# RWKV-7 decoder layer: a scratch layout that joins pairs of tensors by chunk, and another order of VectorE and ScalarE work in the recurrence

### What is the reference?

```python
def rwkv7_recurrence(r, w, k, v, a, b):      # 8 heads of 64
    def step(state, inp):
        r_t, w_t, k_t, v_t, a_t, b_t = inp
        sa = jnp.einsum('bhvk,bhk->bhv', state, a_t)
        state = (state * w_t[:, :, None, :] + sa[..., None] * b_t[:, :, None, :]
                 + v_t[..., None] * k_t[:, :, None, :])
        y_t = jnp.einsum('bhvk,bhk->bhv', state, r_t)
        return state, y_t
...
# in rwkv7_group, behind the recurrence:
    mean = jnp.mean(y, axis=-1, keepdims=True)
    var = jnp.mean(jnp.square(y - mean), axis=-1, keepdims=True)
    y = ((y - mean) * lax.rsqrt(var + GN_EPS) * f(ln_x_w).reshape(RWKV_HEADS, HEAD_DIM)
         + f(ln_x_b).reshape(RWKV_HEADS, HEAD_DIM))
    bonus = jnp.sum(r_h * k_mod * f(r_k), axis=-1, keepdims=True) * v_h
    return (y + bonus).reshape(bsz, t_len, RWKV_WIDTH) * g
```

### What does the change do?

The six scratch tensors become three, `ar`, `bg` and `bk`, of shape (block, 128, 4, chunk, 2, 128 tokens), so that the two tensors of a pair lie side by side in a chunk. Stores write runs of 128 tokens; a/r and bonus/gate are loaded with one transfer instead of two. The identity, the two masks and the two norm parameters are loaded by the recurrence itself at its start, no longer at the end of the first stage. On ScalarE the square root of the variance moves from ahead of `take_u(1)` to behind the copy `x21`. On VectorE the transpose and the first two gaps move ahead of the first mask; the order was mask 0, gap 0, advance 0, transpose, mask 1, gap 1.

```diff
--- before.py
+++ after.py
@@ -306,6 +306,14 @@
 
         FREE = [ptr[:, 0, :], ptr[:, 1, :]]
 
+        def kind(key, b, m):
+
+            return scr[key][b][:, :, :, m, :].rearrange("p j g t -> p (j g) t")
+
+        def tokens(v):
+
+            return v.rearrange("p j (g t) -> p (j g) t", t=SC)
+
         with nc.Block() as block:
             @block.sync
             def _(sp):
@@ -322,9 +330,9 @@
 
                 def store_rk(b):
                     sp.wait_ge(s_rt, ONE + b + 1)
-                    sp.dma_start(scr["r"][:, :, bass.ds(b * TB, TB)], um[:, R0:R0 + PAIRS, :]).then_inc(s_rst, 16)
+                    sp.dma_start(kind("ar", b, 1), tokens(um[:, R0:R0 + PAIRS, :])).then_inc(s_rst, 16)
                     sp.wait_ge(s_kt, ONE + b + 1)
-                    sp.dma_start(scr["k"][:, :, bass.ds(b * TB, TB)], um[:, K0:K0 + PAIRS, :]).then_inc(s_kst, 16)
+                    sp.dma_start(kind("bk", b, 1), tokens(um[:, K0:K0 + PAIRS, :])).then_inc(s_kst, 16)
 
                 def store_ab(b):
 
@@ -394,22 +402,16 @@
                 sp.wait_ge(s_tr, ONE + BLOCKS * KT)
                 sp.wait_ge(s_btst, ONE + 16)
                 sp.wait_ge(s_kst, ONE + 16)
-                for m, key in enumerate(("b", "k")):
-                    for c in range(2):
-                        sp.dma_start(scr["first_bk"][:, :, 2 * c + m, :], scr[key][:, :, c * L:c * L + L]).then_inc(s_head, 16)
+                for c in range(2):
+                    for m in range(2):
+                        sp.dma_start(scr["first_bk"][:, :, 2 * c + m, :], scr["bk"][0][:, :, 0, m, c * L:c * L + L]).then_inc(s_head, 16)
                 sp.wait_ge(s_atst, ONE + 16)
                 sp.wait_ge(s_rst, ONE + 16)
-                for m, key in enumerate(("a_", "r")):
-                    sp.dma_start(scr["first_ar"][:, :, m, :], scr[key][:, :, 0:SC]).then_inc(s_head, 16)
-                for key in ("ident", "strict", "causal"):
-                    sp.dma_start(scr["first_" + key][:, :], const_view(a, key)).then_inc(s_head, 16)
-                with nc.allow_non_contiguous_dma(reason="per-feature parameters, once"):
-                    for key, name in (("lnw", "ln_x_w"), ("lnb", "ln_x_b")):
-                        sp.dma_start(scr["first_" + key][:, :], a[name][0].rearrange("(t p) -> p t", p=P)).then_inc(s_head, 16)
+                sp.dma_start(scr["first_ar"][:, :, :, :].rearrange("p j m t -> p j (m t)"), scr["ar"][0][:, :, 0].rearrange("p j m t -> p j (m t)")).then_inc(s_head, 16)
                 store_rk(BLOCKS - 1)
                 store_ab(BLOCKS - 1)
                 store_top(SOLVED - 1)
-                sp.wait_ge(s_head, ONE + 16 * 11)
+                sp.wait_ge(s_head, ONE + 80)
                 sp.wait_ge(s_below, ONE + 16 * SOLVED)
                 sp.wait_ge(s_ist, ONE + 16 * SOLVED)
                 for s in (s_gst, s_rst, s_kst, s_bst, s_atst, s_btst):
@@ -510,8 +512,8 @@
                         act.wait_ge(s_halo, ONE + b * PAIRS + x + 1)
                         nc.scalar.activation(pin[:, x, HALO:HALO + TB], ppr[f % 2][:, :], ACT.Copy).then_inc(s_prf, 1)
 
-                def store(key, src, b, done):
-                    act.dma_start(scr[key][:, :, bass.ds(b * TB, TB)], src).then_inc(done, 16)
+                def store(key, m, src, b, done):
+                    act.dma_start(kind(key, b, m), tokens(src)).then_inc(done, 16)
 
                 def decay_lora(b):
                     act.wait_ge(s_um, ONE + b * SHIFTED + LORA + 1)
@@ -536,7 +538,7 @@
                     act.wait_ge(s_pst, ONE + b * 16)
                     nc.scalar.activation(gate[:, :, :], pm[:, :, :], ACT.Copy).then_inc(s_gr, 1)
                     act.wait_ge(s_gr, ONE + b + 1)
-                    store("g", gate[:, :, :], b, s_gst)
+                    store("bg", 1, gate[:, :, :], b, s_gst)
 
                 def pool_out(b, r, banks):
                     act.wait_ge(s_plm, ONE + b * 2 + r + 1)
@@ -666,12 +668,12 @@
                         if f == 15:
                             v_rows(b)
                             act.wait_ge(s_bo, ONE + b + 1)
-                            store("bonus", tmp[:, :, :], b, s_bst)
+                            store("bg", 0, tmp[:, :, :], b, s_bst)
                             act.wait_ge(s_bt, ONE + b + 1)
-                            store("b", alpha[:, :, :], b, s_btst)
+                            store("bk", 0, alpha[:, :, :], b, s_btst)
                         if f == 16:
                             act.wait_ge(s_at, ONE + b + 1)
-                            store("a_", dec[:, :, :], b, s_atst)
+                            store("ar", 0, dec[:, :, :], b, s_atst)
                 read_ab(BLOCKS - 1)
                 pool_out(BLOCKS - 1, 0, [pm[:, 2, :], pm[:, 3, :]])
                 pool_out(BLOCKS - 1, 1, [pm[:, 0, :], pm[:, 1, :]])
@@ -1041,11 +1043,11 @@
         y2 = sb("squares", [P, HEADS, H])
         stat = several("stat", 2, [P, 4, HEADS])
         geps = sb("geps", [P, 1])
-        ident = scr["first_ident"]
-        strict = scr["first_strict"]
-        causal = scr["first_causal"]
-        lnw = scr["first_lnw"]
-        lnb = scr["first_lnb"]
+        ident = sb("ident", [P, P])
+        strict = sb("strict", [P, L])
+        causal = sb("causal", [P, L])
+        lnw = sb("lnw", [P, PAIRS])
+        lnb = sb("lnb", [P, PAIRS])
         bank = scr["bank"]
 
         def w_raw(k):
@@ -1201,9 +1203,13 @@
                         for h in range(2):
                             sp.dma_start(xd[n % 2][quad(c, h), :, :], lower[k, g, 1, c, h]).then_inc(s_xl[n % 2], 16)
 
+                def rows(v):
+
+                    return v[:, :, :, :].rearrange("p j m t -> p j (m t)")
+
                 def group(key, n):
 
-                    return scr[key][:, :, n * SC:(n + 1) * SC]
+                    return scr[key][n // BATCH][:, :, n % BATCH].rearrange("p j m t -> p j (m t)")
 
                 vrow = scr["vT"].rearrange("(n c s) x -> n s c x", c=2, s=L)
 
@@ -1213,21 +1219,24 @@
                         n = i + 2
                         if n == 0:
 
-                            sp.sem_inc(s_in[0], 96)
-                            sp.sem_inc(s_par, 80)
+                            sp.sem_inc(s_in[0], 80)
+                            for dst, key in ((ident[:, :], "ident"), (strict[:, :], "strict"), (causal[:, :], "causal")):
+                                sp.dma_start(dst, const_view(a, key)).then_inc(s_par, 16)
+                            with nc.allow_non_contiguous_dma(reason="per-feature parameters, once"):
+                                for dst, name in ((lnw, "ln_x_w"), (lnb, "ln_x_b")):
+                                    sp.dma_start(dst[:, :], a[name][0].rearrange("(t p) -> p t", p=P)).then_inc(s_par, 16)
                             sp.wait_ge(s_xz, ONE + BATCH + 1)
                             spread(0)
                         else:
                             if n > 1:
                                 wait_full(sp, n - 3, "t1")
                                 sp.wait_ge(s_gd, ONE + 2 * (n - 1))
-                            for m, key in enumerate(("b", "k")):
-                                for c2 in range(2):
-                                    sp.dma_start(bk[n % 2][:, :, 2 * c2 + m, :], scr[key][:, :, n * SC + c2 * L:n * SC + c2 * L + L]).then_inc(s_in[n % 2], 16)
+                            for c2 in range(2):
+                                for m in range(2):
+                                    sp.dma_start(bk[n % 2][:, :, 2 * c2 + m, :], scr["bk"][n // BATCH][:, :, n % BATCH, m, tokens(c2)]).then_inc(s_in[n % 2], 16)
                             if n >= BATCH:
                                 sp.wait_ge(s_yd, ONE + 3 * (n - BATCH + 1))
-                            for m, key in enumerate(("a_", "r")):
-                                sp.dma_start(ar[n % BATCH][:, :, m, :], group(key, n)).then_inc(s_in[n % 2], 16)
+                            sp.dma_start(rows(ar[n % BATCH]), group("ar", n)).then_inc(s_in[n % 2], 16)
                             spread(n)
                         sp.dma_start(uv[n % BATCH][rows_of(1), :, :, :].rearrange("s c u v -> s c (u v)"), vrow[n]).then_inc(s_v[n % 2], 16)
                         if n == 1:
@@ -1249,8 +1258,7 @@
                         n = i - 2
                         if n > 1:
                             sp.wait_ge(s_mo, ONE + n - 1)
-                        for m, key in enumerate(("bonus", "g")):
-                            sp.dma_start(bg[n % 2][:, :, m, :], group(key, n)).then_inc(s_in2[n % 2], 16)
+                        sp.dma_start(rows(bg[n % 2]), group("bg", n)).then_inc(s_in2[n % 2], 16)
                     if i >= 0 and i % TURNS == TURNS - 1 and i // TURNS + FIRST < BLOCKS:
                         k = i // TURNS + FIRST
                         store_inv(k)
@@ -1304,7 +1312,7 @@
                     if d and i < N + 2:
                         n = i - 3
                         m = mo[n % 2]
```

(33 more changed lines are left out.)

### Where does the old version spend its time?

The page is one execution under the profiler, slowest core; times in us unless marked ns, Lnnn a source line. Parts: engine busy times, 40 slices in busy tenths (PEclk is TensorE's granted clock), DMA queues, the critical chain, the costliest instruction groups (busy, mean ns, idle before and its releaser), DMA issues.

```text
span 2307.2 us, 39129 instructions
## 1 busy us (share of the span) xinstructions
PE 2194.5 (95%) x14412; PEld 1789.9 (78%) x14412; DVE 1739.5 (75%) x1891; ACT 1120.1 (49%) x1795; POOL 1003.7 (44%) x645
## 2 busy tenths in 40 slices
PE   7999999996888979999999999999999999999998
PEld 5777777775778868877888888788778888887886
DVE  3756798993775536679999998656899999976565
ACT  4646556452445635444444444554544444444543
POOL 4646466560233445527767675100255655541000
PEclk9999999996999889999999999999999999999999
DMA  7364546346577648894443434777643323226774
GB/s 205 91 220 128 192 134 210 95 147 187 133 186 187 163 152 257 275 285 132 134 141 118 145 114 141 249 244 256 222 123 111 112 93 114 91 96 222 244 250 146
DMA packets 460570, 389.04 MB, mean 169 GB/s; under 512 B 108892, under 2 KB 376844, under 8 KB 457100
## 3 DMA queue, kind: packets, MB, share of 16 engines
q1 hardware_dynamic: 434684, 340.96, 48.6%
q10 hardware_dynamic: 25744, 46.14, 5.6%
HBM read 264.87 MB, written 122.16 MB: 168 GB/s over the span
## 4 chain that ended last, share of the span: by engine, by line
PE 53%; DVE 5%; DMA 2%; ACT 2%; issue 2%; SPq 0%; ACTq 0%; POOLq 0%; DVEq 0%; POOL 0%
PE late_bank L133 17%; PE late_bank L135 17%; PE late_bank L134 17%; DVE wt_lo L2858 1%; DVE wt_lo L2812 1%; DMA scratch_a<-p_keep 1%; PE late_bank L2151 1%; ACT wt_hi L2679 1%; DMA o_lo<-scratch_q 0%; DVE p_ub L2821 0%; DVE p_ub L2892 0%; ACT late_bank L2697 0%; DMA raw<-in_w_down 0%; DMA p_keep<-in_w_down 0%; DMA raw<-scratch_td 0%
## 5 line engine op out<-in xcount | busy, mean ns | idle before, releaser
L133 PE MATMUL late_bank<-o_hi,wt_hi 128*128 128x512 f32 x1232 | 481.0, 390 | 8.4 <-ACT p_ub L2630 2.1
L134 PE MATMUL late_bank<-o_lo,wt_hi 128*128 128x512 f32 x1232 | 479.8, 389 | 0.0
L135 PE MATMUL late_bank<-o_hi,wt_lo 128*128 128x512 f32 x1232 | 479.8, 389 | 0.0
L434 POOL TENSOR_TENSOR p_w_lo<-p_w_raw,p_w_hi 128x1024 fp32r<-128x1024 f32 x72 | 190.8, 2650 | 214.6 <-ACT p_w_hi L493 214.6
L133 PEld LDWEIGHTS late_bank<-o_hi,wt_hi 128*128 128x128 f32 x1232 | 231.6, 188 | 60.5 <-issue 9.1
L135 PEld LDWEIGHTS late_bank<-o_hi,wt_lo 128*128 128x128 f32 x1232 | 231.5, 188 | 48.2
L134 PEld LDWEIGHTS late_bank<-o_lo,wt_hi 128*128 128x128 f32 x1232 | 231.5, 188 | 48.0
L2549 POOL TENSOR_TENSOR tsum<-raw 128x512 f32<-128x512 f32 x43 | 103.1, 2398 | 359.7 <-DVE p_ub L2899 178.7
L133 PE MATMUL p_ppr<-p_hT_hi,p_w_hi 128*128 128x512 f32 x576 | 232.8, 404 | 2.5 <-ACT p_ring L504 2.1
L133 PE MATMUL late_bank<-wt_hi 128*128 128x512 f32 x572 | 223.3, 390 | 7.9 <-DVE wt_lo L2858 6.8
L134 PE MATMUL p_ppr<-p_hT_lo,p_w_hi 128*128 128x512 f32 x576 | 225.4, 391 | 0.0
(11 more groups left out here) (322 smaller groups left out, 4555.1 us busy)
## 6 DMA issues: line engine op xcount, KB each, us to landing
raw<-in_w_up SPq DMA_DIRECT2D x88, 512.0 KB, 5.1
p_w_raw<-in_w_in SPq DMA_DIRECT2D x72, 512.0 KB, 3.9
scratch_a<-p_keep SPq DMA_DIRECT2D x22, 1280.0 KB, 4.5
raw<-scratch_a SPq DMA_DIRECT2D x96, 256.0 KB, 3.0
raw<-scratch_td SPq DMA_DIRECT2D x52, 256.0 KB, 3.6
p_keep<-scratch_a SPq DMA_DIRECT2D x47, 256.0 KB, 3.0
scratch_a<-p_keep SPq DMA_DIRECT2D x44, 256.0 KB, 2.0
raw<-in_w_down SPq DMA_DIRECT2D x44, 256.0 KB, 4.2
```

The lines of the kernel that those rows point to most:

```text
L133: nc.tensor.matmul(out, lhs_hi, rhs_hi, start=start, stop=False, skip_group_check=again)
L134: nc.tensor.matmul(out, lhs_hi, rhs_lo, start=False, stop=False, skip_group_check=again)
L135: return nc.tensor.matmul(out, lhs_lo, rhs_hi, start=False, stop=stop, skip_group_check=again)
L434: nc.gpsimd.tensor_tensor(w_lo[i][:, :, :], w_raw[i][:, :, :], w_hi[i][:, :, :].bitcast(F32), ALU.subtract).then_inc(s_wl, 1)
```

### How fast was the old version?

| what | us |
|---|---|
| median of 3 runs | 2313.24 |
| lowest and highest | 2309.05, 2317.29 |
| the profiled execution: time | 2309.05 |
| the profiled execution: span | 2307.2 |
| PE busy | 2194.5 |
| DVE busy | 1739.5 |
| ACT busy | 1120.1 |
| POOL busy | 1003.7 |

### Did it help?

The kernel now needs 2.7% more time.

The changed kernel took 2373.81 us (median, 2372.86 to 2376.77) against 2311.14 us for the kernel before in the same session: ratio 1.027, 95% interval 1.0245 to 1.0294. It is 62.7 us slower; the two profiled spans differ by 2370.2 - 2307.2 = 63.0 us.

What follows compares the result with a forecast made beforehand. The recurrence's order was taken as set by a serial chain per 128-token chunk (TensorE products, ScalarE copies, VectorE state updates). Sum: -12 + 2 + 4 = -6 us, so 2307 us from 2313; range 2291 to 2324.

Steps and rivals of the forecast that it cites:

- the stores are off the path; the layout gets nothing: Layout: halved load packets and store runs quartered to 512 bytes were given no time, the stores being off the path.
- -12 us from the solving iterations: Recurrence, ten solving iterations: about 2 us given back in each, 0.8 taken by costs, 1.2 left, together 12 us.
- The root gives back about 2 us a solving iteration.: ScalarE, recurrence: moving the square root behind the corner copy removes most waits for copies of u, about 2 us each.
- The reciprocal pays up to 3 us.: VectorE, recurrence: the reciprocal now waits for the corner copy, a new stall of up to 3 us before the next chunk.
- Two gaps of about 1 us each ahead of the first mask.: VectorE, recurrence: two solving gaps, about 1 us each, now precede the first mask, which releases the second Gram product.
- The start of the recurrence: Recurrence start: later loads of masks and parameters, and the first gap's wait on a load, cost 4 us together.
- The iterations without solving: Recurrence: six iterations without solving lose about 0.3 us each, the square root's own time, 2 us in all.
- The strongest way to the other side: Recurrence: reciprocal's stall and later mask cost all the root returns plus 0.3 us per solving iteration: +9, 2322 us.
- the 11.10 us given for an iteration without solving: Recurrence: time of a chunk without solving in the sampled window, set against 17.12 us for one with solving.

### Why was the prediction wrong?

The forecast was 2307 us, 6 us faster, range 2291 to 2324. It was 62.7 us slower: some 38 us from the two reorderings acting together in the recurrence, and some 25 us from the short-run stores that hold ScalarE at the block borders. Two steps of the prediction failed, one for each.

**The step "the stores are off the path; the layout gets nothing".** The prediction asked only whether loads came late. The changed layout cuts ScalarE's 1 MB stores into 512-byte runs, four times as many. Three of them follow one another on ScalarE's queue at the end of each token block, behind a fourth transfer. In the changed kernel the issue of the second took 6.21 us and of the third 4.67, where 1.42 and 1.19 stood before. What stands behind a store in ScalarE's program started only when its issue was over, and ScalarE is the engine that hands the next block's activations to TensorE; TensorE stood 9.16 us at the first such border, and 27.5 us in all in the projection stage against 5.9 before. With the layout alone the kernel took 1.0105 times as long (+25.4 us). With the same layout and two of the three stores issued some 30 us later in blocks 0 to 2, it took 1.0001, and TensorE's waits of this kind were back at 5.9 us. Since the bytes, packets, run lengths and queue were the same, the 25 us are the issues standing in a row, not the amount to be moved. The data was indeed in no hurry; the engine that sent it was.

**The step "-12 us from the solving iterations".** Its parts were named rightly and sized as if each stood alone:

- *The root gives back about 2 us a solving iteration.* That came: TensorE's 20.2 us of waits for ScalarE's copies of u (`take_u`) fell to 1.1.
- *The reciprocal pays up to 3 us.* It paid 40.4 us in 14 waits, 2.9 each, up to 3.7, so this size was right. In the sum it counted for almost nothing, because I let the reciprocal and the later mask together take only 0.8 of the 2 us that the root gives back.
- *Two gaps of about 1 us each ahead of the first mask.* They took 4.7 us in the iteration below. The estimate fits the four solving operations at 0.4 us each, and took no account of what GpSimd would do meanwhile.

VectorE's timeline of the changed kernel, one solving iteration, and GpSimd's of the same time:

```profile
635.42 0.20 DVE L1556 RECIPROCAL p_stat<-p_stat 128x8 f32<-128x8 f32 x1 [3.71 <-ACT p_stat L1428]
635.54 0.35 DVE L1456 TENSOR_TENSOR prod<-solve 128x228 f32<-128x228 f32 x1
635.92 1.12 DVE L1458 TENSOR_TENSOR solve<-solve,prod 128x228 f32<-128x228 f32 x1
637.08 0.69 DVE L1512 TENSOR_REDUCE p_stat<-p_y 128x8 f32<-128x512 f32 x1
637.80 0.17 DVE L1514 TENSOR_SCALAR p_stat<-p_stat 128x8 f32<-128x8 f32 x1
637.88 0.70 DVE L1520 STREAM_TRANSPOSE x1u<-p_x 32x512 f32<-32x512 f32 x1
638.51 0.82 DVE L1456 TENSOR_TENSOR prod<-solve 128x220 f32<-128x220 f32 x1
639.36 1.15 DVE L1458 TENSOR_TENSOR solve<-solve,prod 128x220 f32<-128x220 f32 x1
640.55 1.32 DVE L1456 TENSOR_TENSOR prod<-solve 128x210 f32<-128x210 f32 x1
641.91 1.32 DVE L1458 TENSOR_TENSOR solve<-solve,prod 128x210 f32<-128x210 f32 x1
643.26 0.69 DVE L1498 TENSOR_TENSOR am<-late_bank,p_strict 64x512 f32<-64x512 f32 x1
643.99 0.69 DVE L1501 TENSOR_TENSOR p_ark<-late_bank,p_causal 128x512 f32<-128x512 f32 x1
```

```profile
635.71 1.08 POOL L1323 TENSOR_TENSOR p_y<-p_y,p_stat 128x512 f32<-128x512 f32 x1 [18.67 <-DVE p_stat L1556]
638.05 1.04 POOL L1301 TENSOR_TENSOR p_y<-p_y,p_stat 128x512 f32<-128x512 f32 x1 [1.25 <-DVE p_stat L1514]
639.24 1.04 POOL L1306 TENSOR_TENSOR p_squares<-p_y 128x512 f32<-128x512 f32 x1
640.23 1.40 POOL L1317 TENSOR_TENSOR p_mo<-p_mo,p_bg 128x512 f32<-128x512 f32 x1
641.72 1.28 POOL L1319 TENSOR_TENSOR p_mo<-p_mo,p_bg 128x512 f32<-128x512 f32 x1
```

Read the two side by side. The late reciprocal releases GpSimd's scaling at 635.71, and the solving operation beside it takes 1.12 us; its neighbour, half over when GpSimd began, took 0.35. The mean at 637.80 releases GpSimd's next operation, and three more follow it. They fall where the two early gaps now run, whose operations take 0.82, 1.15, 1.32 and 1.32 us. The mask is through at about 644.7. (The 3.71 us ahead of this reciprocal include the one load of ScalarE's function table, 1.28 us, that either kernel has in its recurrence; in the next four solving iterations the wait is 2.60 to 3.14 us, and in the first of these the same four operations took 4.5 us.) In the old order the masks stood there, beside GpSimd's first two operations (608.38 to 610.62); the same iteration of the kernel before, VectorE's masks, then TensorE's second Gram product:

```profile
608.69 0.69 DVE L1490 TENSOR_TENSOR am<-late_bank,first_strict 64x512 f32<-64x512 f32 x1 [0.38 <-PE late_bank L1642]
609.41 0.69 DVE L1493 TENSOR_TENSOR p_ark<-late_bank,first_causal 128x512 f32<-128x512 f32 x1
...
611.31 1.16 PE L1642 MATMUL late_bank<-first_ar,first_bk 64*128 64x128 f32 x16
```

The masks took their 0.69 us in either order. That the stretching is GpSimd's doing is shown by cutting GpSimd's work to one eighth: the 120 solving operations then take 39.1 us in the new order and 39.3 in the old, against 65.0 and 48.4.

The Trainium skill, page "SBUF — State Buffer", section "Who interferes with whom", states that a VectorE instruction with two SBUF inputs contends with a GpSimd instruction that reads SBUF, and that one with at most one SBUF input does not, outside the two-port performance modes. The trace agrees: the solving operations, with both inputs in SBUF, take up to 1.32 us beside GpSimd where such of nearly the same size took 0.36 alone (128x198, at 648.19), and the masks, with one input in PSUM, take 0.69 us beside GpSimd before the change and without it after.

TensorE pays for the late mask twice. Its timeline of the changed kernel:

```profile
644.73 2.08 PE L1650 MATMUL late_bank<-first_ar,first_bk 64*128 64x128 f32 x16 [6.08 <-DVE p_ark L1501]
```

It stood 6.08 us, and the 16 products behind it took 2.08 us, where before, with no wait ahead of them, they took 1.16 us (at 611.31). The granted clock of the first stretch is 0.50 of full speed (644.73 to 646.81), the lower of TensorE's two levels, 1.2 GHz, and that of the second 1.00 (611.31 to 612.47), 2.4 GHz. The granted clock of the whole recurrence fell from 0.85 to 0.79, and TensorE's busy time in it rose from 230.27 to 242.85 us, for which the prediction had no term.

**What the sum left out is the interaction.** With the root alone moved the kernel took 1.0037 times as long, with VectorE's order alone 1.0035, some 7 us each. With both and the old layout it took 1.017, 38.4 us, and its recurrence was as long as that of the changed kernel (307.0 and 307.4 us). What does not add up is TensorE's idle time in the recurrence, its length less the busy time: 38.3 us before, 34.0 with the root alone, 41.3 with VectorE's order alone, and 63.8 with both. TensorE's busy time went from 230.7 us to 243.3, 238.3 and 243.2, so the longer busy time, at a granted clock of 0.81, 0.82 and 0.79 against 0.85, came in full with the root alone. With one of them, the wait for the copies of u that it removes or shortens makes up for most of what it adds. With both, VectorE's new wait, the stretched gaps and the masks lie end to end ahead of the Gram product, and there is no wait left to take them. Of the 38.4 us, some 20 depend on GpSimd's full work (21.1 by the times, 17.5 by the recurrence in the profiles); 17.3 remain with one eighth of it. In the profiles with one eighth the order costs 20.6 us of recurrence: 14.1 are TensorE's busy time (224.5 to 238.6 us, at a granted clock of 0.88 and 0.82) and 6.5 its idle time. How they divide between the reciprocal's wait and the order of gaps and mask was not measured apart.

**The smaller terms.** The start of the recurrence was to cost 4 us: from its first instruction to the second chunk it took 38.2 us before (537.48 to 575.69) and 38.1 after (563.07 to 601.16), so nothing. With the layout alone it took 34.3 us, so the later loads of masks and parameters cost nothing; why that start was shorter is open. The iterations without solving were to lose 0.3 us each. Five of them took 64.7 us before and 68.4 after; four lost 0.3 each (51.9 and 53.0 us together), as forecast, and the fifth 2.6. The strongest way to the other side that I named, 2322 us, was of the right kind (the reciprocal's wait and the later first mask), but its net price of 0.3 us a solving iteration was far too low: it was 34.8 / 9 = 3.9 us. One row was also misread: the 11.10 us given for an iteration without solving stop ahead of its end, and from start to start it took 12.85 us; nothing in the sum rests on it.

The main cause of the 62.7 us, then, is twofold: 38 us from the two reorderings acting together in the recurrence, and 25 us from the short-run stores that hold ScalarE at the block borders.

### What carries over to other kernels?

When a layout shortens the runs of a store, look at the engine that issues it and at what else it must do next, not only at when the data is needed; three such stores in a row held their issuer for 11 to 14 us at each block border here, and each of the two that were issued later held it for 0.5 us. When two reorderings each use the same slack of the other engines, price them together, along one in-order timeline of the engine that both load. And when work moves on VectorE, look at what GpSimd will be doing beside it at its new place.

### What did the runs show of the hardware that I had not expected?

- The issue of a 1 MB store in 512-byte runs by ScalarE took 0.54 us with no other of its stores shortly before it, 1.34 right behind one other, and 6.21 and 4.67 behind two and three. With runs of 2 KB it was 0.54 alone (the gate's store, at 217.50), and 0.58, 1.42 and 1.19 behind one, two and three. So the run length cost nothing in a store issued alone, and up to 4.8 us in one behind others.
- The moved stores landed sooner as well: the median from issue to landing was 13.6 and 10.5 us in the changed kernel, and 7.1 and 6.8 with the two issued later, in the same runs of 512 bytes.
- Cutting GpSimd's work to one eighth made even the old order 18.4 us faster (0.9914), though VectorE was not the busiest engine there.
- Beside GpSimd a solving operation's time hardly followed its size: 1.19 and 1.31 us for 128x84 (at 663.04 and 664.26 in the changed kernel), 1.32 us for 128x210, while alone 128x84 took 0.23 us (at 688.46). GpSimd's two operations beside the first pair took 1.29 and 1.26 us.
